# Unsplit fp32 weights in small expert items, as two 64-column products side by side, and evictions five units behind the splits in large items

## The diff under test

In a small item the weights are no longer split. TensorE multiplies the landed fp32 unit itself: 64 rows are the stationary side, and two products with different weight columns write PSUM partitions 0 to 63 and 64 to 127. ACT and DVE have only the evictions left there, now half as wide on 128 partitions, and the folding products fall away. The down product's two halves of 512 output columns are side by side too, and the scatter reads them from the two halves of the partitions. `unit_used` still counts units; the hi and lo counters now count units of large items alone, and ACT may split the first six units of a large item that follows a small one while the small one still runs. In large items `LAG` is 5 instead of 3. The rows of `w_down` are dealt to partitions two at a time within each unit, so that h is written in order and the turning products read it with a step of two. The gather for a small item makes 64 columns instead of 128.

```diff
-LAG = 3
+LAG = 5
 READY = 4
-ROWS_AT, XE_AT, FINISH_AT = 1, 2, 5
+FINISH_AT = 2
...
-                      .rearrange("e (p j) m -> e p j m", p=128) for s in range(STEPS)]
+                      .rearrange("e (q p j) m -> e q p j m", p=128, j=2) for s in range(STEPS)]
...
-                act.wait_ge(unit_used, nth(i, PER_ITEM, u - HI + 1))
+                if k < HI and after_small:
+                    act.wait_ge(unit_used, nth(i, PER_ITEM, u - HI + 1 - PER_ITEM))
+                else:
+                    act.wait_ge(unit_used, nth(i, PER_ITEM, u - HI + 1))
                 act.activation(whi[u % HI][:, :], moe_raw[k % MOE_RAW][:, :], ACT.Copy).then_inc(hi_ready, 1)
...
+            def small(i, whole):                                            # ACT
+                turn_high(after_item(i, -1), STEPS - 1)
+                xe_small(i)
+                finish(after_item(i, -1), False)
+                for s in range(STEPS):
+                    used(i, u_unit(s) - 1)
+                    act.wait_ge(h_ready, nth(i, STEPS, s))
+                    act.activation(silu[:, 0:WIDTHS[s] // 2], small_gate(s), ACT.Silu).then_inc(silu_ready, 1)
+                    if s == 0:
+                        sel_turned(i)
+                    else:
+                        small_turn_copy(i, s - 1)
...
+            def small(i, before, whole):                                    # DVE
+                turn_low(before, STEPS - 1)
+                finish_add(after_item(i, -1))
+                for s in range(STEPS):
+                    n = WIDTHS[s] // 2
+                    dve.wait_ge(unit_used, nth(i, PER_ITEM, U_MOE + u_unit(s) + n_units(s)))
+                    dve.wait_ge(silu_ready, nth(i, STEPS, s + 1))
+                    dve.wait_ge(turned, nth(i, STEPS, s))
+                    dve.tensor_tensor(hb[:, 0:n], silu[:, 0:n], small_up(s), ALU.mult).then_inc(h_ready, 1)
+                    if s == 1:
+                        next_sel(i, False)
...
+            def small_in(i, unit, s, dst):                                  # TensorE
                 kk_n = KD // n_units(s)
+                half = WIDTHS[s] // 2
                 for q in range(n_units(s)):
-                    w_hi, w_lo = taken(i, unit + q)
+                    w = arrived(i, unit + q)
                     for kk in range(kk_n):
                         k = kk_n * q + kk
-                        for o in range(WIDTHS[s] // 512):
-                            w = slice(WIDTHS[s] * kk + 512 * o, WIDTHS[s] * kk + 512 * o + 512)
-                            last = both_parts(P[:, bank + o, :], xe_hi[:, k], w_hi[:, w], w_lo[:, w], k == 0, k == KD - 1)
+                        for b in range(2):
+                            at = WIDTHS[s] * kk + half * b
+                            last = pe.matmul(dst[HALVES[b]], xe_f[:, k], w[:, at:at + half], start=k == 0, stop=k == KD - 1)
                     last.then_inc(unit_used, 1)
...
             def small_down(i, s):
                 pe.wait_ge(ht_ready, nth(i, STEPS, s + 1))
+                tiles = WIDTHS[s] // 128
                 for q in range(n_units(s)):
-                    w_hi, w_lo = taken(i, d_unit(s) + q)
+                    w = arrived(i, d_unit(s) + q)
                     for kk in range(2):
                         n = 2 * q + kk
-                        for o in range(2):
-                            w = slice(D * kk + 512 * o, D * kk + 512 * o + 512)
-                            last = both_parts(P[:, 4 + o, :], ht_hi[:, 128 * n:128 * n + 128], w_hi[:, w], w_lo[:, w],
-                                              s == 0 and n == 0, s == STEPS - 1 and n == WIDTHS[s] // 128 - 1)
+                        x = 128 * (n % (tiles // 2)) + SMALL * (n // (tiles // 2))
+                        for b in range(2):
+                            at = D * kk + 512 * b
+                            last = pe.matmul(P[HALVES[b], 4, :], ht_f[:, x:x + SMALL], w[:, at:at + 512],
+                                             start=s == 0 and n == 0, stop=s == STEPS - 1 and n == tiles - 1)
                     last.then_inc(unit_used, 1)
```

More of the change, by code:

```diff
@@ L215, in nth, with of_large @@
     return n * i + c
+def of_large(b, n, c):
+    return b[0] * n + (n * b[1] + c)
 def after_item(i, d):
@@ L310, in trunk_kernel @@
         xe_lo = sb("xe_lo", [128, KD, CHUNK], F32R)
+        base[0] -= 2 * 4 * KD * CHUNK
+        xe_f = sb("xe_f", [128, KD, SMALL])
+        base[0] += 2 * 4 * KD * CHUNK - 4 * KD * SMALL
         turn_top = base[0]
@@ L483, in moe_lo, with tile_of @@
             return moe_raw_lo[k % MOE_RAW][:, :]
[L485 to L490, removed]
+        def tile_of(rows, n):
+            return rows[:, 256 * (n // 2):256 * (n // 2) + 256].rearrange("t (p j) -> t p j", j=2)[:, :, n % 2]
         def turn_banks(s):
             return P[:, 6:8, :].rearrange("p b n -> p (b n)") if s < STEPS - 1 else P[:, 1, :]
-        def folded(s):
-            return (P[:, 6, :], P[:, 7, :]) if s < STEPS - 1 else (P[:, 1, 0:256], P[:, 1, 256:512])
         def wide(bank, s):
@@ L504, in scatter_bank, with small_gate, small_up, small_turned @@
             return (6, 7, 4, 5)[n]
+        HALVES = (slice(0, SMALL), slice(SMALL, 2 * SMALL))
+        def small_gate(s):
+            return P[:, s % 2, 0:WIDTHS[s] // 2]
+        def small_up(s):
+            return P[:, 2 + s % 2, 0:WIDTHS[s] // 2]
+        def small_turned(s):
+            return P[:, (6, 7, 6, 5)[s], 0:WIDTHS[s] // 2]
         block = ctx.enter_context(nc.Block())
@@ L558, in load_expert @@
                         for q in range(n_units(s - 1)):
-                            load(d_unit(s - 1) + q, w_down[s - 1][e, :, 2 * q:2 * q + 2, :], 2)
+                            load(d_unit(s - 1) + q, w_down[s - 1][e, q], 2)
             def expert_of(n):
@@ L849, in _, with gathered_rows, xe_high, xe_small @@
             split_item_hi(0, 3)
[L851 to L859, removed]
+            def gathered_rows(w):
+                return P[:, 6:8, :].rearrange("p b (k t) -> p (b k) t", t=CHUNK)[:, :, 0:w]
+            def xe_high(i):
+                act.wait_ge(gathered, nth(i, 1, 1))
+                act.activation(xe_hi[:, :, :], gathered_rows(CHUNK), ACT.Copy).then_inc(xe_hi_ready, 1)
+            def xe_small(i):
+                act.wait_ge(gathered, nth(i, 1, 1))
+                act.activation(xe_f[:, :, :], gathered_rows(SMALL), ACT.Copy).then_inc(xe_ready, 1)
+            xe_high(0)
+            def finish(i, was_small):
                 act.wait_ge(unit_used, nth(i, PER_ITEM, U_MOE + PER_ITEM))
-                act.activation(ys[:, :].rearrange("p (b n) -> p b n", b=2), P[:, 4:6, :], ACT.Copy).then_inc(ys_ready, 1)
+                if was_small:
+                    act.activation(ys[:, 0:512], P[:, 4, :], ACT.Copy).then_inc(ys_ready, 1)
+                else:
+                    act.activation(ys[:, :].rearrange("p (b n) -> p b n", b=2), P[:, 4:6, :], ACT.Copy).then_inc(ys_ready, 1)
             def used(i, k):
@@ L873, in sel_turned, with small_turn_copy, large @@
                 act.activation(sel_t[:, :], P[:, 7, 0:2 * CHUNK], ACT.Copy).then_inc(selt_ready, 1)
[L875 to L883, removed]
+            def small_turn_copy(i, s):
+                act.wait_ge(turned, nth(i, STEPS, s + 1))
+                act.activation(ht_f[:, 0:WIDTHS[s] // 2], small_turned(s), ACT.Copy).then_inc(ht_ready, 1)
+            def large(i, first, after_small, whole=False):
+                if after_small:
+                    small_turn_copy(after_item(i, -1), STEPS - 1)
+                    xe_high(i)
                 for k in range(PER_ITEM):
                     if not (first and k < READY):
[L886 to L895, removed]
+                        split_item_hi(i, k, after_small)
+                    if after_small and k == FINISH_AT:
+                        finish(after_item(i, -1), True)
                     done = k - LAG
@@ L906, in large @@
                         sel_turned(i)
[L907 to L947, removed]
-                        sel_turned(i)
-                if last:
-                    rows_high(i, b)
-                    xe_high(after_item(i, 1), False)
@@ L953, in _ @@
-            large(0, True, True)
+                if whole:
+                    turn_high(i, STEPS - 1)
+                    xe_high(after_item(i, 1))
+                    finish(i, False)
+            def small(i, whole):
[7 more added lines that the diff above has]
+                    if s == 0:
+                        sel_turned(i)
+                    else:
+                        small_turn_copy(i, s - 1)
+                if whole:
+                    small_turn_copy(i, STEPS - 1)
+                    xe_high(after_item(i, 1))
+                    finish(i, True)
@@ L954, in _ @@
+            large(0, True, False)
             with act.Fori(0, (NE - 2) // 2) as p:
-                small((p, 1), p, False)
-                large((p, 2), False, True, after_small=p)
```

(180 more changed lines are left out.)

56 lines of the change are left out of this document (20 added, 36 removed).

## The computation

```python
def swiglu(x, w_gate, w_up, w_down):
    return (jax.nn.silu(x @ w_gate) * (x @ w_up)) @ w_down

def moe_swiglu(x, router_w, w_gate, w_up, w_down):
    ...
    for e in range(N_EXPERTS):          # 8 experts, D = 1024, F = 3584, all float32
        y = y + gates[:, e:e + 1].astype(x.dtype) * swiglu(xf, w_gate[e], w_up[e], w_down[e])
    return y.reshape(b, t, d)
```

## The kernel as it stood

| | before |
|---|---|
| time, median of 3 runs (lowest to highest) | 1541.51 us (1539.16 to 1541.8) |
| the profiled execution, its own time | 1545.21 us |
| its span in the trace | 1543.4 us |
| TensorE busy (products) | 1427.4 us, 92% |
| DVE busy | 1180.2 us, 76% |
| ACT busy | 980.9 us, 64% |
| DMA read and written | 424.04 MB and 1.05 MB |
| chain of waits that ended last | PE 66%, DVE 10%, ACT 10%, issue 6% |

### One profiled run, no edit

How to read it: one execution, slowest core, us unless ns; L and a number is a source line. 1 busy time by engine, 2 the same in 40 slices (tenths; PEclk the granted TensorE clock), 3 DMA queues, 4 the chain that set the end, 5 groups by cost and what they waited for, 6 DMA issues and landing times.

```text
span 1543.4 us, 19946 instructions
## 1 busy us (share of the span) xinstructions
PE 1427.4 (92%) x7733; PEld 1213.4 (79%) x7733; DVE 1180.2 (76%) x978; ACT 980.9 (64%) x770; POOL 27.3 (2%) x22
## 2 busy tenths in 40 slices
PE   7986899999878959999899999989999999999997
PEld 6985899999877858788677887767887777888775
DVE  5776445453768567998898888988989888888895
ACT  5545344342268336667986677895867987766893
POOL 0001000000022000000000000000000000000000
PEclk9988899999998969999999999999999999999999
DMA  9320355455344649999998999998999999999980
GB/s 300 110 82 28 110 160 169 141 178 163 105 124 147 263 175 361 333 366 346 409 396 324 374 358 337 408 413 321 364 368 340 399 408 345 350 365 332 400 351 29
DMA packets 148536, 426.38 MB, mean 276 GB/s; under 512 B 6624, under 2 KB 64608, under 8 KB 134112
## 3 DMA queue, kind: packets, MB, share of 16 engines
q1 hardware_dynamic: 148448, 425.11, 74.9%
HBM read 424.04 MB, written 1.05 MB: 275 GB/s over the span
## 4 chain that ended last, share of the span: by engine, by line
PE 66%; DVE 10%; ACT 10%; issue 6%; ACTq 0%; DVEq 0%
PE P L1520 46%; PE P L1876 5%; PE P L1877 5%; ACT whi L832 4%; PE P L1901 3%; DVE raw_lo L1252 3%; DVE over_gates_lo L1252 2%; PE P L1791 2%; PE P L1805 2%; ACT whi L620 1%; ACT hb L946 1%; DVE xbf L1210 1%; PE P L1836 1%; ACT s_t L915 0%; PE P L1543 0%
## 5 line engine op out<-in xcount | busy, mean ns | idle before, releaser
L1252 DVE TENSOR_TENSOR raw_lo<-raw,whi 128x2048 fp32r<-128x2048 f32 x168 | 375.0, 2286 | 25.7 <-ACT whi L832 25.6
L1252 DVE TENSOR_TENSOR over_gates_lo<-over_gates_raw,whi 128x2048 fp32r<-128x2048 f32 x144 | 324.5, 2286 | 21.7 <-ACT whi L832 20.8
L832 ACT ACTIVATE whi<-raw 128x2048 fp32r<-128x2048 f32 x168 | 312.0, 1909 | 28.2 <-PE P L1520 28.2
L832 ACT ACTIVATE whi<-over_gates_raw 128x2048 fp32r<-128x2048 f32 x144 | 267.2, 1910 | 12.7 <-DMA over_gates_raw<-in_moe_w_gate 7.6
L1520 PE MATMUL P<-hn_hi,whi 128*128 128x272 f32 (+1 forms) x640 | 189.2, 296 | 14.7 <-DVE hn_lo L1007 12.9
L986 DVE TENSOR_TENSOR raw_lo<-raw,whi 128x2048 fp32r<-128x2048 f32 (+3 forms) x72 | 151.9, 2132 | 60.5 <-ACT whi L620 60.5
L1876 PE MATMUL P<-whi,xe_hi 128*128 128x512 f32 x448 | 182.2, 407 | 11.9 <-DVE over_gates_lo L1252 6.7
L1520 PE MATMUL P<-hn_hi,raw_lo 128*128 128x272 f32 (+1 forms) x640 | 187.5, 293 | 0.0
L1520 PE MATMUL P<-hn_lo,whi 128*128 128x272 f32 (+1 forms) x640 | 187.4, 293 | 0.0
L1520 PE MATMUL P<-whi,xe_hi 128*128 128x512 f32 x448 | 181.0, 404 | 4.9 <-DVE xe_lo L1392 3.8
L1520 PE MATMUL P<-whi,xe_lo 128*128 128x512 f32 x448 | 177.5, 396 | 0.0
(11 more groups left out here) (286 smaller groups left out, 2486.0 us busy)
## 6 DMA issues: line engine op xcount, KB each, us to landing
raw<-in_moe_w_up SPq DMA_DIRECT2D x64, 1024.0 KB, 6.2
raw<-in_moe_w_gate SPq DMA_DIRECT2D x64, 1024.0 KB, 5.8
over_gates_raw<-in_moe_w_down SPq DMA_DIRECT2D x64, 1024.0 KB, 7.2
over_gates_raw<-in_moe_w_gate SPq DMA_DIRECT2D x48, 1024.0 KB, 7.7
raw<-in_moe_w_down SPq DMA_DIRECT2D x40, 1024.0 KB, 7.8
over_gates_raw<-in_moe_w_up SPq DMA_DIRECT2D x32, 1024.0 KB, 7.1
over_xb_raw<-in_moe_w_up SPq DMA_DIRECT2D x16, 1024.0 KB, 6.4
raw<-in_w_in_even SPq DMA_DIRECT2D x10, 1024.0 KB, 10.7
```

What stands on the lines that cost most here:

```text
L832: act.activation(whi[u % HI][:, :], moe_raw[k % MOE_RAW][:, :], ACT.Copy).then_inc(hi_ready, 1)
L1252: dve.tensor_tensor(moe_lo(k), moe_raw[k % MOE_RAW][:, :], whi[u % HI][:, :].bitcast(F32), ALU.subtract).then_inc(lo_ready, 1)
```

## Forecast, written ahead of the run

Prediction: TensorE bounds large items, DVE's splits small ones; after the change the loads become the limit. 733 us, plus 713 us for 285 MB at 400 GB/s, plus 20 us gives 1466 us; predicted 1468 us, range 1430 to 1600 us.

## On the chip

The edit saved 6.5% of the run time.

| | before | after |
|---|---|---|
| time, median (lowest to highest) | 1541.43 us (1539.16 to 1541.8) | 1440.86 us (1439.32 to 1443.23) |
| ratio after to before, 95% interval | | 0.9352 (0.9334 to 0.937) |
| span of the profiled execution | 1543.4 us | 1440.3 us |
| DVE busy / ACT busy | 1180.2 / 980.9 us | 787.9 / 635.9 us |

The kernel became 6.5% faster, about 100 us. From the page of the kernel after: busy time by engine, slices of loaded GB/s (36 us each), the chain that ended last, and the costliest group of splits (to set beside the earlier trace rows and the table of before).

The account below looks back on a forecast made before the run.

Parts of the forecast that it names:

- The two halves run at once, 72 us for the products: In a small item, 168 fp32 products of 512 columns take 72 us if both array halves overlap, 143 us otherwise.
- The loads become the limit: For a large and a small item together, 88 MB at 400 GB/s need 220 us, more than TensorE's 212 us.
- 212 us for a large and a small item (127 + 85): TensorE's predicted need after the change: about 127 us for a large item plus 85 us for a small one.
- The sum: Whole kernel: 141 MB loaded by 733 us, 285 MB at 400 GB/s in 713 us, then 20 us: 1466 us.
- DVE's splits set the pace of a small item, TensorE needs only 80 us: Small item before: DVE splits 42 units at 2.29 us, 96 us, beside evictions; TensorE's 336 products need 80 us.
- The later evictions and the ordered h count nothing: They free ACT and DVE only where TensorE is already full, so the prediction counted no gain for them.
- The way to the other side: Halves run one after the other: small items about 155 us instead of 114, kernel about 1700 us; chance of slower 0.24.

## Afterwards

### Why the prediction was right, and where its numbers were off

The main cause: a small item no longer needs split weights, and its fp32 products cost TensorE no more than the pairs of fp32r products did (0.44 us against 2 x 0.234 us), because two of 64 columns run at once. With both products of a pair sent to the same half of the array, and nothing else changed, the kernel took 1709.9 us (one run) instead of 1440.9. The four small items became 100 us shorter (116 us down to 94, 89, 89, and the last one from 105 to 80); the large items, 124 us before, stayed at 122 to 126. The first scatter came 7.5 us earlier too, but four variants of the old kernel that are nearly the same up to there differ by up to 6.7 us.

What lay on a small item before, by runs. About 13 us were waits for splits: with the splits of ACT and DVE halved in the old kernel, a small item took 102.8 us instead of 116.0, with TensorE full. The other 102.8 us were TensorE's own work from one scatter to the next, and the new form needs about 88: 168 products at 0.44 us are 74 us where 336 at 0.234 us were 79, and the folding (3.5 us in a step of 1024 columns) became a turning of 0.7 us, some 10 us less in an item. In the second and third small item after, TensorE is busy for 87.6 us.

Of these 28 us the loads keep little back. At 412 GB/s the 88 MB of a large and a small item last 214 us; TensorE's own work in the two is 88 + 122 = 210 us; and the three pairs from scatter to scatter took 219.9, 215.7 and 211.6 us. TensorE and the loads now stand almost level. In the first pair TensorE stood idle for 6 us, and after two of the waits its granted clock was 0.53 for 3.6 us and 0.80 for 8.7 us.

Point by point:

- "The two halves run at once, 72 us for the products" held: 16 products in 7.04 us.
- "The loads become the limit" held, but only just. From the first small item on they run at 406 to 413 GB/s in most slices, and each large item's start waits about 2 us for its first unit (a load that lands 23 us after its issue stands in the chain). But TensorE is busy for 98% of the time from 700 to 1360 us. Its 212 us for a large and a small item (127 + 85) were sized well: 210 us measured, as 122 + 88.
- The sum was 733 us, then 285 MB at 400 GB/s (713 us), then 20 us. The mis-sized term is the loading: by 733 us the new kernel already had 144 MB instead of 141, and the rest came by 1424 us, in 691 us, at a mean of about 407 GB/s. Some 16 us followed the last load: 733 + 691 + 16 = 1440 us. The slices of before already had 408 to 413 where buffers were free.
- "DVE's splits set the pace of a small item, TensorE needs only 80 us" was the step that failed, though it moved no term of the sum. It left out the folding, gather and scatter: TensorE's own work, from scatter to scatter, was 102.8 us. With DVE's split alone halved the old kernel fell to 1520.3 us, a small item to 111 us, and DVE then waited for ACT; with most of the folding left out it took 1519.6 us. In a small item TensorE (91 to 93% busy), DVE (88%) and ACT (82%) were each close to full and waited for each other in turn; the change relieves all three.
- "The later evictions and the ordered h count nothing" held for the evictions: three units behind instead of five, the new kernel took 1446.0 us, with intervals of the ratio that overlap. The new order of rows in the loads changed nothing either: with the old order 1438.0 us. Neither the ordered writing of h nor the early split of a large item's first six units nor the narrower gather was tried by itself.
- The way to the other side was sized rightly: 1700 us forecast for halves one after the other, 1709.9 us measured when both products of a pair were sent to one half. A small item then took 152.7 us, where 155 was forecast (before it took 116 us, not the 114 named).

### What to carry to other kernels

When three engines are each 80 to 95% busy in a stage, it may be that none of them sets its pace alone: here halving one's work gave 5 us of 116, halving two gave 13, and another 15 lay in the third's own work. Count every product of a stage on TensorE, the small foldings too, before calling another engine the limit. For a stage that becomes load-bound, a good estimate of its time is bytes by the best rate that the slices have shown where buffers were free: 214 us for a pair here, with 215.7 us measured on average. That more savings on the engines would now buy little follows from these numbers, and was not tried.

### What the runs showed of the hardware

- Two fp32 products of 64 columns, on the two halves of the array, cost together what one costs by itself: 32 records in 7.04 us against 16 records in 7.03 us when both use the same half. The two alternated between the halves; no other order was tried.
- Loads of 1 MB ran at 406 to 413 GB/s in most slices of the last 700 us, while TensorE, ACT and DVE worked, and whether a down unit was one block or rows 32 KB apart made no difference (410 and 411 GB/s).
- A trace's "DMA share" of 0.99 did not mean that the loads set the pace: in the kernel before it stood at 392 GB/s with a load landing some 6 to 8 us after its issue, and with only the splits halved the loads of a small item rose to 405 to 407 GB/s; after, at 1.02, the landings took 15 to 18 us (medians).
- TensorE's granted clock fell after some waits. In the first small item of the kernel before, after an idle stretch of 2.8 us, fp32r products started 0.43 us apart instead of 0.234 for 6 us, at a granted clock of 0.51 (1.2 GHz instead of 2.4). The item was no longer for it (116.1 us against 116.0 in the next); TensorE's idle time in it was 8 us instead of 10. In the kernel after, where TensorE's own work fills a small item, the first one fell to 0.53 for 3.6 us after a wait and took 93.9 us, with 4 us of idle time; the next two stayed at full clock, with 2 us of idle time, and took 89.5 and 89.3 us.
